# Coefficients of the peer mix at other remainders modulo 256 bytes

**Profiler page.** One profiled execution on the slowest core, in us unless ns is written; L12 is line 12 of the kernel. 1 busy time (PEld: TensorE's weight loads), 2 busy tenths in 40 slices (PEclk: granted clock), 3 DMA queues, 4 the chain that ended last, 5 costly groups with the idle time before them and its releaser, 6 DMA issues. The chain is left out here.

```text
span 3553.1 us, 54182 instructions
## 1 busy us (share of the span) xinstructions
PE 3298.7 (93%) x21481; PEld 2965.4 (83%) x21481; DVE 2519.4 (71%) x3069; ACT 1917.6 (54%) x2116; POOL 107.0 (3%) x56
## 2 busy tenths in 40 slices
PE   5989899899887899999999998997788999999999
PEld 5989899899886788888888877995688999968887
DVE  7865566487754788888888876644664987685665
ACT  3545444363653676777777664643533455555454
POOL 1000000010000011011101100000000000000000
PEclk9999999899997999999999999998898999999999
DMA  7830366457031799999999984541043555305554
GB/s 269 283 120 29 124 252 235 169 194 257 6 119 72 282 370 366 366 363 366 366 366 362 369 324 162 185 175 43 25 154 118 191 194 189 125 1 190 194 192 157
DMA packets 291524, 739.27 MB, mean 208 GB/s; under 512 B 12817, under 2 KB 12818, under 8 KB 285586
## 3 DMA queue, kind: packets, MB, share of 16 engines
q1 hardware_dynamic: 291346, 736.85, 58.1%
HBM read 735.75 MB, written 1.05 MB: 207 GB/s over the span
## 5 line engine op out<-in xcount | busy, mean ns | idle before, releaser
L2233 DVE TENSOR_TENSOR weight_ring_low<-weight_ring,weights_high 128x2048 fp32r<-128x2048 f32 x224 | 508.5, 2311 | 99.5 <-ACT weights_high L2170 98.6
L2170 ACT ACTIVATE weights_high<-weight_ring 128x2048 fp32r<-128x2048 f32 x224 | 415.9, 1909 | 1.9 <-DMA weight_ring<-in_moe_w 1.9
L2098 PE MATMUL psum_all<-weight_ring_low,expert_in_turn_high 128*128 128x512 f32 x896 | 350.8, 392 | 0.0
L3379 PE MATMUL psum_all<-peer_h_high,expert_rows_high 128*128 128x256 f32 x1024 | 284.2, 277 | 5.1 <-DVE expert_rows_low L3427 5.1
L3379 PE MATMUL psum_all<-peer_h_high,expert_rows_low 128*128 128x256 f32 x1024 | 283.7, 277 | 0.0
L3379 PE MATMUL psum_all<-peer_h_low,expert_rows_high 128*128 128x256 f32 x1024 | 283.6, 277 | 0.0
L477 PE MATMUL psum_all<-h_high_projections,high_projections 128*128 128x256 f32 x960 | 269.6, 281 | 12.4 <-DVE h_low_projections L342 9.6
L477 PE MATMUL psum_all<-h_low_projections,high_projections 128*128 128x256 f32 x960 | 266.9, 278 | 0.0
L477 PE MATMUL psum_all<-h_high_projections,weight_ring_low 128*128 128x256 f32 x960 | 266.9, 278 | 0.0
L2233 DVE TENSOR_TENSOR weight_ring_low<-weight_ring,first_weights_high 128x2048 fp32r<-128x2048 f32 x112 | 257.6, 2341 | 2.4 <-issue 2.4
L3401 ACT ACTIVATE expert_rows_high<-expert_rows 128x1024 fp32r<-128x1024 f32 x128 | 135.7, 1062 | 173.9 <-PE psum_all L3379 172.1
(11 more groups left out here) (660 smaller groups left out, 9309.7 us busy)
## 6 DMA issues: line engine op xcount, KB each, us to landing
weight_ring<-in_moe_w SPq DMA_DIRECT2D x336, 1024.0 KB, 5.2
weight_ring<-in_w_in SPq DMA_DIRECT2D x48, 2048.0 KB, 8.6
expert_rows<-in_peer_down SPq DMA_DIRECT2D x128, 512.0 KB, 3.2
expert_rows<-in_peer_up SPq DMA_DIRECT2D x128, 512.0 KB, 3.2
weight_ring<-in_ffn_halves SPq DMA_DIRECT2D x42, 1024.0 KB, 6.7
branch_out<-in_ada_w SPq DMA_DIRECT2D x64, 512.0 KB, 9.4
weight_ring<-in_w_out SPq DMA_DIRECT2D x6, 2048.0 KB, 9.1
weight_ring<-in_ada_w SPq DMA_DIRECT2D x4, 2048.0 KB, 14.1
```

The source lines that it names most:

```text
L2098: mm = pe.matmul(k.ps[:, q, :], x[:, c], w[:, c], start=(c == 0 and n == 0), stop=(c == KC - 1 and n == 2))
L2170: act.activation(high[q][:, h * HALF:(h + 1) * HALF], k.ring[:, q, h * HALF:(h + 1) * HALF], ACT.Copy).then_inc(high_made[q], 1)
L2233: dve.tensor_tensor(k.low[:, q, part], k.ring[:, q, part], high[q][:, part].bitcast(F32), ALU.subtract).then_inc(low_made[q], 1)
L3379: mm = pe.matmul(half(k.ps, 2 * (s % 3)), w, x[:, c], start=(c == 0 and q == 0), stop=(c == KC - 1 and q == 2))
```

**Old kernel.**

| what | value |
|---|---|
| median of 3 runs | 3554.39 us (3549.09 to 3554.94) |
| the profiled execution: its time, its span | 3554.92 us, 3553.1 us |
| TensorE matmuls busy | 3298.7 us, 93% of the span, 21481 instructions |
| VectorE busy | 2519.4 us, 71% |
| ScalarE busy | 1917.6 us, 54% |
| data moved | 739.27 MB, mean 208 GB/s |

**Reference program.**

```python
def one_block(args):
    hb, ib, gb = args                       # tokens, chosen experts, gates
    u = expert_down[ib]
    act = jax.nn.gelu(jnp.einsum('bld,blhkd->blhk', hb, u), approximate=False)
    coef = (gb * act.astype(F32)).astype(hb.dtype)
    vv = expert_up[ib]
    return jnp.einsum('blhk,blhkd->bld', coef, vv)
```

**Patch.** The rounded coefficients begin 64 bytes and their rests 192 bytes further on in the area. Divided by 256, their addresses then leave 0 and 128 in place of 192 and 192; the rows that they are multiplied by stay at 192. No instruction, buffer count or order is changed.

```diff
-        self.coef_high = units("peer_coef_high", PEER_RAW + PEER_HIGH, 1, F32R, [P, 4, T])
-        self.coef_low = units("peer_coef_low", PEER_RAW + PEER_HIGH + 1, 1, F32R, [P, 4, T])
+        self.coef_high = units("peer_coef_high", PEER_RAW + PEER_HIGH, 1, F32R, [P, 4, T], 64)
+        self.coef_low = units("peer_coef_low", PEER_RAW + PEER_HIGH + 1, 1, F32R, [P, 4, T], 192)
```

**After the run.** About level: a run takes 0.3% more time than it did.

| | kernel before | changed kernel |
|---|---|---|
| median of 7 runs each | 3552.64 us (3549.09 to 3554.94) | 3563.30 us (3559.45 to 3567.38) |
| ratio | | 1.003, 95% interval 1.0019 to 1.0041 |
| span of the profiled execution, granted clock | 3553.1 us, 0.966 | 3559.4 us, 0.968 |
| the mix's 1536 matmuls on the chain | 348.17 us | 358.39 us |

The account below looks back on a forecast made before the run. The prediction took TensorE to bound the peer mix, where the change acts, and summed the effect on the path that sets the end to 0 us. It forecast 3554 us, between 3545 and 3564, with chance 0.80 for the same.

Parts of the forecast that it names:

- TensorE bounds the mix: Peer mix: its 1536 matmuls run unbroken on the chain of waits, 348.17 us, TensorE always busy at clock 1.00.
- The passes of ScalarE and VectorE have room: Peer mix: passes take 2.69 us from buffer release to data, needed 5.4 us after release; tens of ns stay hidden.
- The down stage shows that unequal places cost nothing: Down stage: 256-column matmuls at unequal places take 113.0 ns, the mix's same 0.44 ns a column; nothing to win back.
- That equal remainders are at no disadvantage: Peer mix: a gain needs equal remainders (192 and 192) to slow TensorE's reads now; claimed they do not, 0 us.
- The way to the slower side: Peer mix: reads at 0 and 128 meet row writes at 192 worse, 14 ns a matmul, 21 us, 3575 us; slower: 0.12.

**Why the prediction was wrong: the down stage's matmuls are of another width.**

The main cause: in the mix, matmuls of 512 columns run at 226.7 ns each while stationary coefficients and moving rows have the same remainder of 256 bytes, and at 233.3 ns with the coefficients at 0 and 128 against rows at 192. Over 1536 matmuls that is 348.17 us against 358.39 us, 10.2 of the 10.7 us by which the kernel's median grew (3552.64 to 3563.30 us).

- **TensorE bounds the mix: right.** It was never idle there, before or after, at a granted clock of 1.00, and the whole loss appeared on its piece of the chain.
- **The passes of ScalarE and VectorE have room: right.** They took what they took before (417 ns for a coefficient pass that took 420), and ScalarE's wait for TensorE grew from 182.4 to 191.9 us.
- **The down stage shows that unequal places cost nothing: the step that failed.** The prediction took that stage's stationary operands at 64 and 192 against a moving one at 0, and its 113.0 ns for 256 columns, as a measure for the mix. The offset is the same 64 bytes one way or the other as in the changed mix, but the matmuls have 256 columns, not 512. When the changed mix was split into matmuls of 256 columns, at the same places and with the work of all other engines left out behind its first twelve units (TensorE alone, below), it took 348.18 us; with 512 columns and the same work left out it took 358.40. The comparison was of another case, and the sum of 0 us on the critical path should have been 10.2 us. That 3563.30 us still falls inside the stated range, 3545 to 3564 us, is luck: no term of the sum stood for this loss.
- **That equal remainders are at no disadvantage: right, and more than that.** The prediction asked only whether equal places cost something. In 512-column matmuls they are the ones that cost least of those tried: with the other engines' work left out in the same way and both operands moved to 0, the mix ran at 443 matmuls in 100 us as it did with both at 192, while the same coefficients at 0 against rows at 192 managed 131 in 30 us where equal places managed 134.
- **The way to the slower side: its direction came true by another cause.** The prediction put that way down to the writes of the rows and priced it at 14 ns a matmul, 3575 us. The price was 6.7 ns. With the passes and the row loads left out of all but the first twelve units, the changed mix took 358.40 us and the earlier one 348.19 us, so no writer and no transfer has a part in it.

What the trace cannot show is how the load of one matmul's coefficients and the stream of another's rows meet. They overlap in time: in both kernels the next load starts 2 to 4 ns after a matmul. The load itself does not become longer, with a median of 187 or 188 ns in both. That the loss lies between these two reads is inferred from the place of one against the other being all that matters with TensorE alone. Why 256 columns escape was not tried further; that run halves the width and doubles the loads at once. The unequal places tried are all 64 bytes apart, one way or the other, so what another distance costs is open. Nor do the costs add up load by load: with only the rounded coefficients at 0 the mix took 356.70 us, with only the rests at 128 it took 354.14 us, 8.5 and 6.0 us more, against 10.2 us for both.

The Trainium skill, "SBUF — State Buffer", section "Who interferes with whom", gives TensorE two independent read ports, one for the moving operand and one for weight loads, and says that TensorE and ScalarE never wait on anyone. For TensorE, and as far as other engines go, the runs agree: the mix takes the same with them and without (348.17 and 348.19 us, 358.39 and 358.40 us).

The Trainium skill, "TensorE: Matmul & The Clock Gate", section "Step-by-step: what each phase is for", says that loading the next tile's weights takes no SBUF read bandwidth from the running matmul. Here the measurement differs and decides: with TensorE alone, the pace of 512-column matmuls goes from 226.7 to 233.3 ns with nothing changed but where the weights lie against the rows. That it is read bandwidth which is lost is inferred, as said above.

**What to carry to other kernels.**

A pace taken from another stage as evidence must come from matmuls of the same width: at the same unequal addresses, matmuls of 256 columns lost nothing and those of 512 lost 3%. Where TensorE is never idle and its clock is full, the addresses of stationary and moving operands are still a thing to measure, by counting the matmuls that start in 100 us (442 or 430 here). Leaving out all other engines' work in one stage, in both versions, tells in two runs whether a loss is TensorE's own.

**What the runs showed of the hardware that was not expected.**

The place of the weights in memory, against that of the rows that stream past them, changes the pace of float32 matmuls with 512 columns by 3% (226.7 to 233.3 ns), with no other engine or transfer active. The distance between starts, worked out from the trace's records, was 226 or 227 ns for each matmul before; in the changed kernel it ran from 226 to 239 ns in a pattern of twelve that came back in each unit, 2800 ns in sum against 2720. The loss is not confined to the matmuls beside a moved load: with only the rests of the coefficients at 128, four of a unit's twelve loads, ten of its twelve distances grew.
